# Where a token gather un-shuffles its columns: in the transpose's read or in the matmul's write

### What is the reference?

```python
logits = (x @ w_router + b_router).astype(jnp.float32)
top_vals, top_idx = lax.top_k(logits, TOP_K)            # 4 of 32 experts
gates = jax.nn.softmax(top_vals, axis=-1).astype(x.dtype)
...
def expert_block(args):
    xb, e = args                                        # rows of x routed to expert e
    h = xb @ w_up[e] + b_up[e]                          # 1024 -> 2 x 1024
    h_glu = jnp.minimum(h[:, :D_FF], SWIGLU_LIMIT)
    h_lin = jnp.clip(h[:, D_FF:], -SWIGLU_LIMIT, SWIGLU_LIMIT)
    act = h_glu * jax.nn.sigmoid(SWIGLU_ALPHA * h_glu) * (h_lin + 1.0)
    return act @ w_down[e] + b_down[e]                  # 1024 -> 1024
...
y = jnp.einsum('tk,tkd->td', gates, y_assign)
```

### Which lines change?

The gather now writes its 512 results in the interleaved order: source column 256c + 2p + k goes to position 256c + 128k + p of the bank. The transposes then read four contiguous blocks of 128 columns. `xs` has the same contents as before.

```diff
                     for i, (marks, rows) in enumerate(parts):
                         for half in range(2):
-                            mm = pe.matmul(bank[half * CAP:(half + 1) * CAP, X, :], marks, rows[:, half * 512:(half + 1) * 512],
-                                           start=(i == 0), stop=(i == len(parts) - 1))
+                            mm = pe.matmul(bank[half * CAP:(half + 1) * CAP, X, :].rearrange("q (c k p) -> q c p k", c=2, k=2),
+                                           marks, rows[:, half * 512:(half + 1) * 512], start=(i == 0),
+                                           stop=(i == len(parts) - 1))
                     mm.then_inc(xg_psum, 1)
 
                 def turn_x(n):
 
                     pe.wait_ge(xg_copied, n + 1)
                     for j in range(4):
-                        at = j // 2 * 2 * P + j % 2
-                        mm = pe.transpose(bank[:, X, j * P:(j + 1) * P], xg[:, at:at + 2 * P - 1:2], ident[:])
+                        mm = pe.transpose(bank[:, X, j * P:(j + 1) * P], xg[:, j * P:(j + 1) * P], ident[:])
                     mm.then_inc(xt_psum, 1)
```

### Where does the old version spend its time?

The page is one execution under the profiler, slowest core; times in us unless marked ns, Lnnn a source line. Parts: engine busy times, 40 slices in busy tenths (PEclk is TensorE's granted clock), DMA queues, the critical chain, the costliest instruction groups (busy, mean ns, idle before and its releaser), DMA issues.

```text
span 1148.1 us, 12350 instructions
## 1 busy us (share of the span) xinstructions
PE 1101.1 (96%) x5258; PEld 458.7 (40%) x5259; DVE 372.8 (32%) x542; ACT 156.2 (14%) x307; POOL 9.0 (1%) x22
## 2 busy tenths in 40 slices
PE   6999996999999999999999999999999999999996
PEld 4888874233333333333333333333333333333322
DVE  1337503233333333333333333333333322233324
ACT  3121114211111111111111111111111111100112
POOL 1000000000000000000000000000000000000001
PEclk9999997899999999999999999999999999999999
DMA  7476560899999999999999999999999999999992
GB/s 241 142 264 257 206 243 11 323 428 427 428 427 428 428 427 428 426 428 428 428 426 427 428 428 428 428 427 428 428 428 427 427 428 428 428 427 428 427 408 109
DMA packets 52724, 431.39 MB, mean 376 GB/s; under 512 B 5494, under 2 KB 24922, under 8 KB 28060
## 3 DMA queue, kind: packets, MB, share of 16 engines
q1 hardware_dynamic: 52236, 430.48, 90.1%
q10 hardware_dynamic: 432, 0.10, 0.0%
HBM read 427.00 MB, written 3.48 MB: 375 GB/s over the span
## 4 chain that ended last, share of the span: by engine, by line
PE 64%; DMA 17%; DVE 1%; issue 0%; POOL 0%; POOLq 0%; SPq 0%; ACT 0%; DVEq 0%
PE bank L1057 34%; PE bank L1076 13%; PE bank L1100 7%; DMA ring_b<-in_w_up 7%; DMA ring_a<-in_w_up 7%; PE bank L1030 4%; DMA ring_a<-in_w_down 3%; PE bank L1068 2%; PE bank L1039 2%; PE bank L1049 1%; PE bank L1107 1%; PE bank L1136 0%; PE bank L1123 0%; POOL st L1008 0%; DVE h_tok L1462 0%
## 5 line engine op out<-in xcount | busy, mean ns | idle before, releaser
L1057 PE MATMUL bank<-ring_a,xs 128*64 128x512 f32 x1376 | 328.5, 604 | 8.3 <-DMA ring_a<-in_w_up 6.3
L1411 DVE TENSOR_TENSOR h_tok<-h_tok,bank 128x1024 f32<-128x1024 f32 (+1 forms) x96 | 116.8, 1217 | 357.0 <-PE bank L1100 346.0
L1057 PEld LDWEIGHTS bank<-ring_a,xs 128*64 128x64 f32 x1376 | 90.7, 137 | 191.5 <-issue 181.4
L1057 PE MATMUL bank<-ring_b,xs 128*64 128x512 f32 x672 | 159.7, 600 | 3.0 <-DMA ring_b<-in_w_up 3.0
L1076 PE MATMUL bank<-ring_a,av 128*64 128x512 f32 x656 | 150.7, 596 | 0.7 <-DMA ring_a<-in_w_down 0.6
L401 PE MATMUL bank<-ring_b 128*128 128x264 f32 x448 | 106.1, 399 | 1.6 <-DVE h_tok L751 1.0
L1100 PE MATMUL bank<-y_rows,spread 64*128 64x512 f32 x372 | 101.9, 624 | 0.3 <-DVE h_tok L1411 0.3
L401 PEld LDWEIGHTS bank<-ring_b 128*128 128x128 f32 x448 | 87.7, 197 | 17.5 <-DVE h_tok L751 1.2
L1057 PEld LDWEIGHTS bank<-ring_b,xs 128*64 128x64 f32 x672 | 44.0, 136 | 92.0 <-issue 87.9
L1076 PEld LDWEIGHTS bank<-ring_a,av 128*64 128x64 f32 x656 | 45.1, 137 | 87.0 <-issue 84.1
L1076 PE MATMUL bank<-ring_b,av 128*64 128x512 f32 x336 | 78.2, 596 | 0.0
(11 more groups left out here) (200 smaller groups left out, 588.7 us busy)
## 6 DMA issues: line engine op xcount, KB each, us to landing
ring_a<-in_w_up SPq DMA_DIRECT2D x86, 2048.0 KB, 27.3
ring_b<-in_w_up SPq DMA_DIRECT2D x42, 2048.0 KB, 30.3
ring_a<-in_w_down SPq DMA_DIRECT2D x41, 2048.0 KB, 29.8
ring_b<-in_w_down SPq DMA_DIRECT2D x21, 2048.0 KB, 30.3
ring_b<-in_w_in SPq DMA_DIRECT2D x14, 1024.0 KB, 5.2
ring_b<-in_w_out SPq DMA_DIRECT2D x4, 1024.0 KB, 5.9
ring_a<-in_w_down SPq DMA_DIRECT2D x4, 1024.0 KB, 31.1
ring_a<-in_state_ret SPq DMA_DIRECT2D x1, 2048.0 KB, 12.3
```

What stands on the lines that cost most here:

```text
L1057: mm = pe.matmul(bank[half * CAP:(half + 1) * CAP, H + b, :].rearrange("q (k p) -> q p k", k=4), x, src[:, half * FF + b * 512:half * FF + ...
L1411: tt(rows, rows, bank[0:m, C:C + 2, :], ALU.add).then_inc(comb_added, 1)
```

### How long did it take before?

| | |
|---|---|
| median of 3 executions | 1146.57 us (1145.69 to 1150.06) |
| the profiled execution | 1150.06 us, span from first to last instruction 1148.1 us |
| TensorE matmul / weight load | busy 96% / 40% |
| VectorE, ScalarE | busy 32%, 14% |
| DMA | 431.39 MB, mean 376 GB/s; 427 to 428 GB/s from 230 us to the last chunk |
| granted TensorE clock | 0.986 of full speed over the span |

### What happened to the run time?

Run time went up by 2.3%.

The changed kernel takes 1173.28 us (median of 4, 1172.46 to 1174.43), the kernel before 1146.13 us (median of 4, 1144.70 to 1150.06): 1.0232 times as long, 95% interval 1.0205 to 1.0260, or 27.2 us more. 1175 us had been forecast, with + 26.6 us as its sum.

What follows compares the result with a forecast made beforehand. DMA was taken as the bound, 29.37 us per expert against TensorE's 28.32. Gather + 44.7, transposes - 5.4 and slack - 12.7 gave + 26.6 us on 1150.06, 1176.7 us; 1175 us was given, own range 1170 to 1182, overall 1145 to 1182.

Steps and rivals of the forecast that it cites:

- The gather's write: In the 30 bf16 gathers on TensorE, stepped output adds 1.49 us per gather, 44.7 us in all.
- a choice between bounds: Stepped bf16 gather matmuls cost between 108 ns (no added cost) and 214 ns each; the upper value was taken.
- The fp32 gathers: The 2 fp32 gathers write with a step at no added cost; nothing booked.
- The transposes: Reading weight loads without a step saves TensorE 0.17 us per expert, 5.4 us in all.
- The slack: TensorE's waits for transfers among the experts and at the end can absorb 12.7 us of added work.
- The sum: TensorE's path: + 44.7 - 5.4 = + 39.3 us, less 12.7 us, giving + 26.6 us.
- Costs nothing in all up to the slack: Work added to TensorE among the experts is free up to 12.7 us in all, and costs whole beyond it.
- Profiled execution and median: Profiled execution was 3.5 us above the median; in transfers, time stays 1176.7 us; ahead of the experts, median is 1173.2.

Runs made afterwards that it cites:

- pair and step-of-two kernels: Changed kernel with other output orders: neighbouring pairs kept together, each 256 words behind the one before, 1145.21 us; results written with a step of two words, 1174.16 us.
- taking the transfers away: Kernel before, loading half of each weight chunk from the tenth on: 1131.60 us; changed kernel with the same half chunks: 1172.53 us.
- experts 10 to 17: Kernel before with stepped write and contiguous transposes for experts 10 to 17 alone: 1144.67 us against 1145.00 us, ratio 0.9999.
- 24 to 31: Kernel before with stepped write and contiguous transposes for experts 24 to 31 alone: 1145.89 us against 1145.38 us, ratio 1.0009.
- the 15 even ones: Kernel before with stepped write and contiguous transposes for the 15 even experts from 2 to 30: 1152.75 us against 1145.38 us, ratio 1.0073.
- two experts: Kernel before with stepped write and contiguous transposes for experts 2 and 3 alone: 1147.56 us, ratio 1.0024.

### Why was the prediction right, and where it was not?

- **The gather's write, the step that carries the sum.** Forecast at 3.0 us per gather, + 1.49 us; measured 3.00 us and + 1.49 us. Two of its statements were a choice between bounds, and the pair and step-of-two kernels decide them: bf16 results are written at one per clock where neighbours come together, at one per two clocks where they don't. (The 14 matmuls are 7 pairs side by side, one for each half of the bank's partitions: 1.51 / 7 = 0.216 us and 3.00 / 7 = 0.429 us for 512 columns, which take 0.213 us at 2.4 GHz.) The fp32 gathers cost nothing more, as booked. The Trainium skill (PSUM — Partial Sum Buffer, Specifications (TRN2)) has "any non-contiguous AP slows matmuls significantly". The measurements differ from that in two ways: the pattern of separate pairs is not in one run and keeps 379 ns, and the stepped fp32 outputs keep 592 ns. The Trainium skill (Advanced Engine Details and Errata, PSUM Cachelines) also says that every two consecutive elements should be contiguous for best throughput. With that the bf16 traces agree: 379 ns with the pairs whole, 592 ns and more with them split.
- **The transposes: sized wrongly.** Forecast a gain of 0.17 us per expert, measured 0.09 us (0.68 to 0.59 us), so 2.9 us over 32 experts and not 5.4 us. I divided a piece of the chain by its count. Eight contiguous transposes take 1.02 us and four take 0.59 us: four more cost 0.43 us, 0.108 us each, and 0.16 us is paid once per group. Of the 43 ns that I took for the step's cost, 20 ns were that fixed part spread over four in place of eight. That the step costs in the weight load was right: 209 ns went to 140 ns.
- **The slack: a term left out at either end.** Forecast 12.7 us. I took thirty equal experts; but the last one has no gather and no transposes, 1.51 + 0.68 us less, so the slack up to there was 12.8 us and not 10.6 us. At the end the last part could not have started at 1121.96 us even without the transfer: in the changed kernel it waits 0.89 us for VectorE's `av`, and starts at 1147.44 us, 1.06 us behind 1142.95 + 3.43 us. So only 0.7 us of the 1.8 us there was slack. 12.8 + 0.3 + 0.7 = 13.8 us, and taking the transfers away gave 13.9 us, in the traces too.
- **The sum.** 44.7 - 2.9 - 13.8 = + 28.0 us, against + 27.9 us between the two traces from the ninth chunk's load on, and + 27.2 us between the medians (23.5 to 29.8 us by the interval). My + 26.6 us came near in part by luck, because the transposes' gain, too large by 2.5 us, and the slack, too small by 1.1 us, pull in opposite directions.
- **"Costs nothing in all up to the slack".** This holds from about 260 us on (experts 10 to 17 and 24 to 31; with the 15 even ones TensorE sets the end and one sum of slack gives the time), and fails at the start: 2.6 us for two experts. I had read the DMA's share of 1.0 from 230 us on as proof that nothing could starve it; it tells that the DMA was busy, not how few loads it had left. For the full change this does not add, since there TensorE sets the pace: no matmul waits for a transfer.
- **Profiled execution and median.** I left open where the 3.5 us lay by which the profiled execution was above the median. The traces name a part of it. Of the kernel before, then of the changed one, stretches in the first two gathers:

```profile
203.00:211.00 8.00, 6.52 (x18) 1.98 (x16) 3.87 (x5) 1.65 (x2) 0.00 (x0) 0.50 1.02 408
```

```profile
201.00:211.00 10.00, 8.52 (x34) 2.65 (x32) 3.57 (x5) 1.65 (x2) 0.00 (x0) 0.83 0.78 306
```

In the one the clock stood at 0.50, its lower level of 1.2 GHz, until 211 us; in the other it was at the upper level for the greater part, 0.83 on average. Gather, transposes and first matmuls up to the load that waits for them took 17.0 us there (198.71 to 215.67 us) and 15.0 us here (196.41 to 211.42 us). These 2.0 us lie ahead of nearly all of the changed work, and the same stretch differs between kernels with the same work in it (14.8 us with experts 10 to 17 changed, 16.9 us with experts 24 to 31), so it is no effect of the change. Comparing single executions would have made it one: the spans differ by 23.7 us, the medians by 27.2 us.

### What carries over to other kernels?

When a permutation must be paid somewhere, put it where the engine has rate to spare: in the moving operand's read it cost 8 ns per 512 columns of bf16, in the weight load some 20 ns per block, in a bf16 matmul's output twice the time. A pattern that is free for fp32 matmuls, which bring a result every two clocks, is no evidence for bf16 ones. And with two resources near balance (28.32 against 29.37 us here), add up the slack over the span, item by item to its last round, and look at the start apart: a stream that has only a few loads queued loses time at once.

### What the hardware did that I had not expected

Pairs of results 256 words apart are written as fast as one unbroken run (379 ns, 1.51 us per 14). The bf16 weight loads of the gather read 152 ns with the stepped output and 108 to 110 ns without, though nothing in them was changed. And 2.8 us of added matmul time in experts 2 and 3 cost 2.6 us, where 11.2 us in experts 10 to 17 cost nothing.
